# Modulation blocks moved between stages, and the next recurrent round's factors made earlier, in a two-layer hybrid diffusion step

**Trace summary.** How to read it: one execution, slowest core, us unless ns; L and a number is a source line. 1 busy time by engine, 2 the same in 40 slices (tenths; PEclk the granted TensorE clock), 3 DMA queues, 4 the chain that set the end, 5 groups by cost and what they waited for, 6 DMA issues and landing times.

```text
span 2382.3 us, 33138 instructions
## 1 busy us (share of the span) xinstructions
PE 2200.0 (92%) x13296; PEld 1985.7 (83%) x13296; DVE 1113.3 (47%) x1769; ACT 844.2 (35%) x1378; POOL 146.2 (6%) x150
## 2 busy tenths in 40 slices
PE   5999998898888998999989999898988889999997
PEld 3999997755777898999979999895567778899997
DVE  2343344565555445344453433537555554444444
ACT  3332334333224235333343333443422333343333
POOL 1000002001220000000000000300022200100001
PEclk7999999969998999999999999999799999999999
DMA  6554562311001343543235445622100023423422
GB/s 245 212 191 189 212 254 97 116 59 54 4 1 53 129 154 128 216 168 132 100 131 213 175 176 201 230 99 82 55 1 3 1 106 124 151 97 103 153 102 76
DMA packets 43957, 297.35 MB, mean 125 GB/s; under 512 B 4865, under 2 KB 6209, under 8 KB 14529
## 3 DMA queue, kind: packets, MB, share of 16 engines
q1 hardware_dynamic: 42336, 294.83, 33.3%
q10 hardware_dynamic: 1504, 0.95, 0.1%
HBM read 293.24 MB, written 2.52 MB: 124 GB/s over the span
## 4 chain that ended last, share of the span: by engine, by line
PE 84%; DVE 9%; ACT 2%; issue 2%; DVEq 1%; DMA 0%; ACTq 0%; POOLq 0%; SPq 0%
PE ps L409 21%; PE ps L410 21%; PE ps L411 21%; PE ps L712 3%; PE ps L838 3%; PE ps L452 3%; PE ps L776 2%; PE ps L643 2%; DVE w_lo L1129 1%; PE ps L612 1%; PE ps L718 1%; PE ps L461 1%; PE ps L695 1%; ACT w_hi L902 1%; PE ps L625 1%
## 5 line engine op out<-in xcount | busy, mean ns | idle before, releaser
L1129 DVE TENSOR_TENSOR w_lo<-ring,w_hi 128x1024 fp32r<-128x1024 f32 (+3 forms) x408 | 454.9, 1117 | 867.3 <-ACT w_hi L902 867.0
L902 ACT ACTIVATE w_hi<-ring 128x1024 fp32r<-128x1024 f32 (+3 forms) x408 | 395.1, 970 | 804.9 <-PE ps L411 631.3
L409 PE MATMUL ps<-hA_hi,w_hi 128*128 128x384 f32 x1776 | 612.5, 345 | 55.2 <-DVE hA_lo L1115 46.7
L410 PE MATMUL ps<-hA_lo,w_hi 128*128 128x384 f32 x1776 | 603.3, 340 | 0.0
L411 PE MATMUL ps<-hA_hi,w_lo 128*128 128x384 f32 x1776 | 603.1, 340 | 0.0
L409 PEld LDWEIGHTS ps<-hA_hi,w_hi 128*128 128x128 f32 x1776 | 339.2, 191 | 84.8 <-issue 74.2
L410 PEld LDWEIGHTS ps<-hA_lo,w_hi 128*128 128x128 f32 x1776 | 339.4, 191 | 0.3
L411 PEld LDWEIGHTS ps<-hA_hi,w_lo 128*128 128x128 f32 x1776 | 338.9, 191 | 0.0
L409 PE MATMUL ps<-hid_hi,w_hi 128*128 128x384 f32 x704 | 237.0, 337 | 0.0
L410 PE MATMUL ps<-hid_lo,w_hi 128*128 128x384 f32 x704 | 236.6, 336 | 0.0
L411 PE MATMUL ps<-hid_hi,w_lo 128*128 128x384 f32 x704 | 236.6, 336 | 0.0
(11 more groups left out here) (235 smaller groups left out, 2513.0 us busy)
## 6 DMA issues: line engine op xcount, KB each, us to landing
ring<-wstream SPq DMA_DIRECT2D x224, 1024.0 KB, 4.8
ring<-wstream SPq DMA_DIRECT2D x64, 704.0 KB, 4.2
small<-small_d SPq DMA_DIRECT2D x2, 3976.0 KB, 14.1
const<-const_d SPq DMA_DIRECT2D x1, 2056.0 KB, 9.1
x<-x_d SPq DMA_DIRECT2D x1, 1536.0 KB, 14.6
out_y<-x SPq DMA_DIRECT2D x1, 1536.0 KB, 5.1
const<-const_d SPq DMA_DIRECT2D x1, 387.0 KB, 3.4
out_k<-big ACTq DMA_DIRECT2D x2, 128.0 KB, 2.2
```

What stands on the lines that cost most here:

```text
L409: mm(out, stat_[0], mov[0], start=start, stop=False)
L410: mm(out, stat_[0], mov[1], start=False, stop=False)
L902: A(w_hi[:, m % 2, 0:c1 - c0], ring[:, slot, c0:c1], ACT.Copy).then_inc(hi_ready.sem, 1)
L1129: v.tensor_tensor(w_lo[:, m % 2, 0:c1 - c0], ring[:, slot, c0:c1], w_hi[:, m % 2, 0:c1 - c0], ALU.subtract).then_inc(split_ready.sem, 1)
```

**Starting point.**

| what | value |
|---|---|
| median of 3 runs | 2377.31 us (2377.27, 2377.31, 2384.89) |
| the profiled execution's own time | 2384.12 us |
| span of the profile | 2382.3 us |
| PE busy | 2200.0 us (92%) |
| DVE, ACT, POOL busy | 1113.3, 844.2, 146.2 us |
| chain that ended last | PE 84%, DVE 9%, ACT 2%, issue 2% |
| mean granted TensorE clock | 0.953 |
| bytes read | 293.24 MB, 124 GB/s over the span |

**Reference program.**

```
mod = silu(cond) @ ada_w + ada_b          # 9 vectors of 1024, for context and for latents
h = rmsnorm(x) * (1 + sc1) + sh1
x += 0.5 * g1 * swiglu_1(h)               # width 2816
h = rmsnorm(x) * (1 + scm) + shm
x += gm * (sum over 3 branches of sigmoid(gate_b) * (branch_b @ w_br)) @ w_o
h = rmsnorm(x) * (1 + sc2) + sh2
x += 0.5 * g2 * swiglu_2(h)
```

**Change tried.** Modulation blocks are placed elsewhere. Layer 0 keeps 11 in `up00`; the other 53 stand in: `mid` (1, ahead of `up01`), the gaps `n1` and `n2` of layer 0 and `n0` and `n1` of layer 1 (4 each), the attention (12 in each layer, one in every second step), the ends of recurrent rounds 0 and 1 of layer 0 (`rw`, 2 each), the gap ahead of the gates of layer 0 (`gn`, 3) and the out projection of layer 0 (5, one after a tile). `up01` and `up10` of layer 0 and `up00` and `up01` of layer 1 have none any more.

`ada_cols` becomes two transposes; VectorE sums their columns (`tensor_reduce`), and the bias is added in `take_mod`. In the prologue the first weight block comes ahead of the last two modulation blocks, and the split, the root and the reciprocal are issued ahead of those blocks' copies. `running_sums` of the next round moves from level 6 to level 3, `decays` into levels 3 and 4, and `factors` is cut in two and moved behind four of the additions in levels 4 to 6; results of levels 1 to 5 go to banks 2 and 3 in place of 4 and 5. The `small` parameters are requested before `down01` and not after it, and GpSimd's bias table waits until the gap `n1` is over.

```diff
+ADA_PT = [
+    {"up00": (8, HALF), "mid": (19, 1), "n1": (20, 4), "attn": (24, 12), "rw": (36, 4), "gn": (40, 3), "out": (43, 5),
+     "n2": (48, 4)},
+    {"n0": (52, 4), "n1": (56, 4), "attn": (60, 12)}]
+PROLOGUE = [("ada", i) for i in range(6)] + [("first", 0)] + [("ada", i) for i in range(6, ADA0)]
...
             def ada_cols(chunk, src, out, slot, behind=0):
                 pe.wait_ge(rows_ready.sem, chunk + 1)
-                pe.wait_ge(mod_done.sem, chunk + 1)
+                pe.wait_ge(mod_done.sem, chunk + 1 - behind)
                 for j in range(2):
-                    last = mm(out[:, 2 * j:2 * j + 2], src[:, j * P:(j + 1) * P],
-                              C("pick"), start=True, stop=True)
+                    last = nc.tensor.transpose(out[:, j * P:(j + 1) * P], src[:, j * P:(j + 1) * P], ident)
...
+            def norm_gap(layer, n, place, at_layer):
+                sumsq(layer, n, parts=(0,))
...
+                for c in range(count + 1):
+                    if c < count:
+                        if c == 1:
+                            pe.wait_ge(down_free.sem, down_free.at(layer, 16 * (1 + n // 2) if n != 2 else 16))
+                        ada_rows(block_of(blocks[c]), ps[:, BUBBLE[c], 0:256])
+                    if c == 0:
+                        sumsq(layer, n, parts=(1,))
+                    if c:
+                        ada_cols(first + c - 1, bubble_rows[c - 1], ps[:, BUBBLE[c - 1], 256:512],
+                                 blocks[c - 1] % SLOTS, c - 1)
...
+            def gap_rows(layer, place):          # ScalarE, called ahead of shift()
+                first, count = ADA_PT[layer].get(place, (0, 0))
+                for c in range(count):
+                    ada_rows(first + c, bubble_rows[c], ps[:, BUBBLE[c], 0:256])
...
# TensorE, attention step n
-                        if step == 1 and j < NEXT[layer]:
-                            pe.wait_ge(mod_done.sem, ADA_AT[layer, "mix"] + j + 1)
-                            ada_rows(block_of(AT[layer]["ada_next"] + j), ps[:, 7, 0:256])
+                    if n % 2 and n // 2 < count:
+                        pe.wait_ge(mod_done.sem, first + n // 2 + 1)
+                        ada_rows(block_of(ada_blocks(layer, "attn")[n // 2]), ps[:, 7, 0:256])
...
# TensorE, recurrence
-                        if m == LEVELS - 1 and rd < 2:
+                        if m == 3 and rd < 2:
                             running_sums(rd + 1)
...
# ScalarE, recurrence
+                        if rd < 2 and m in (3, 4):
+                            decays(rd + 1, (m - 3,))
                     if rd < 2:
-                        decays(rd + 1)
...
# VectorE, recurrence
+                            if rd < 2 and (m, grp) in ((4, 1), (5, 1)):
+                                key_factors(rd + 1, m - 4)
+                            if rd < 2 and (m, grp) in ((5, 0), (6, 0)):
+                                value_factors(rd + 1, m - 5)
...
-                    if rd < 2:
-                        factors(rd + 1)
                     dve.drain()
                     dve.wait_ge(y_psum.sem, y_psum.at(layer, rd + 1))
...
# GpSimd
                 pool.wait_ge(small_landed.sem, small_landed.at(layer, 16))
+                pool.wait_ge(h_ready.sem, h_ready.at(layer, 16))
```

More of the change, by code:

```diff
@@ L807, in _ @@
                     last.then_inc(y_psum.sem, 1)
+                    if rd < 2 and "rw" in ADA_PT[layer]:
+                        first, blocks = ADA_PT[layer]["rw"][0] + 2 * rd, ada_blocks(layer, "rw")[2 * rd:2 * rd + 2]
+                        for c in range(2):
+                            ada_rows(block_of(blocks[c]), ps[:, (6, 1)[c], 0:256])
+                        for c in range(2):
+                            ada_cols(first + c, (rows_third, rows_first)[c], ps[:, (6, 1)[c], 256:512],
+                                     blocks[c] % SLOTS, c)
                 pe.wait_ge(round_done.sem, round_done.at(layer, 3))
@@ L1158, in ffn @@
                 for half in range(2):
[L1159 removed]
+                    name = f"up{f}{half}"
+                    p0, loop = PA[name], name in ADA_PT[layer]
                     for t in range(HALF):
@@ L1188, in ffn, with gap_cols @@
                     split_through(layer, min(p0 + 2 * KT + 1, NPIECE - 1))
+            def gap_cols(layer, place):
+                first, count = ADA_PT[layer].get(place, (0, 0))
+                for c in range(count):
+                    ada_cols(first + c, ps[:, BUBBLE[c], 256:512])
             for c in range(ADA0):
-                ada_cols(c, ps[:, 6 + c % 2, 0:4])
+                if c == ADA0 - 2:
+                    split_through(0, 1)
+                    inverse_root(0, 0)
+                ada_cols(c, ps[:, 6 + c % 2, 0:256])
             for layer in range(DEPTH):
-                split_through(layer, 1)
+                if layer:
+                    split_through(layer, 1)
                 take_mod(layer, 0, 2)
@@ L1431, in _ @@
                         last.then_inc(state_ready.sem, 1)
+                        if "rw" in ADA_PT[layer]:
+                            for c in range(2):
+                                ada_cols(ADA_PT[layer]["rw"][0] + 2 * rd + c, ps[:, (6, 1)[c], 256:512])
                     else:
@@ L1639, in put @@
             v = v.reshape(P, -1)
-            out[AT[layer][name] + i, :, 0:v.shape[1]] = v
+            out[weight_blocks(layer, name)[i], :, 0:v.shape[1]] = v
         def tiles(m):
```

317 lines of the change are left out of this document (208 added, 109 removed).

**Estimate beforehand.** TensorE was taken to end the kernel nearly everywhere, full, waiting or at its lower clock. Savings in the up loops, recurrence and prologue less costs in attention, gaps and out projection gave -41.3 us: 2336 us, range 2306 to 2366.

**Outcome.** Change in run time: -1.8%.

The changed kernel takes 2339.52 us (median of four runs, 2333.39 to 2340.89) where the kernel before took 2380.27 beside it: a ratio of 0.9823, 95% interval 0.9802 to 0.9844. A later set of six runs of the same kernel gave 2338.11 and 0.9817 (0.9786 to 0.9847). The forecast was 2336 us and -41.3; the medians differ by -40.8 and the profiled executions, 2384.12 and 2338.83, by -45.3. So the total came out as forecast. The stages did not all do so, and the interesting part is which of them were off and cancelled.

A forecast was written before the change was run, and what follows sets the result against it.

The forecast's parts named there:

- Blocks out of the loops: Up tiles: four halves without modulation blocks save 63.6 us; one block put back as `mid` costs 1.6.
- Gaps, out projection, prologue, gap before the gates: Separate terms: norm gaps +12.0, out projection +7.0, prologue -7.0, before the gates +3.2; GpSimd's table moved behind the gap -2.0.
- The late fourth block: Norm gaps: the fourth block waits for a freed ring slot, so ScalarE's shift starts 3.0 us late, +12.0 over four.
- the upper bound's reason: Norm gaps: TensorE's clock falls in the wait and the rows take 1.07 us more, 16 in place of 12.0.
- Attention: 24 blocks where there were 9: 15 more at 1.39 less 0.13 us, a price from both clock levels, +18.9.
- the second rival: Attention: dense rows in every second step raise the clock sooner, 18 us won, -59, 2318 us; chance 0.17.
- Projection and preparation: Projection and preparation of the attention: forecast at 0, no change.
- Recurrence: Four round transitions: earlier factors less `rw` blocks and delayed additions, net -8.8 us, bounds -4 and -13.
- the 12.2 of the four waits: Recurrence: factors made earlier remove TensorE's wait of 3.06 us in each of four transitions, 12.2 us gained.
- the 2.0 for additions held up: Recurrence: moved pieces sometimes hold up an addition on VectorE, charged 0.5 us for each transition, 2.0.
- the 1.4 for the `rw` blocks: Layer 0's recurrence: two `rw` blocks per transition take some 3.4 us in a 3.06 wait, about 0.7 delay each, 1.4.
- The rule weighed against the change: Attention: transposes not counting as TensorE activity would lengthen the low-clock stretch and end slower; that rival, 2417 us, chance 0.05.

The follow-up runs named there:

- the second profile: The changed kernel run once more, unaltered, for a second profile of the same instructions; 2338.11 us.
- the kernel with thin rows: Changed kernel with row matmuls of the first six blocks of each attention cut down (32 of 256 columns), loads, copies, transposes and sums kept; 2350.37 us.
- the three experiments built on the kernel before: Kernel before with only running sums, decays and factors moved (0.9944), with constant rows in the attention (1.0029), or with those rows and transposes (1.0064).
- the recurrence part alone: Kernel before with only running sums in level 3 and decays and factors inside the levels, no block moved; 2362.84 us, 0.9944.
- the placement alone: Changed kernel with running sums, decays and factors put back as before, all 53 blocks staying where the change puts them; 2346.67 us, 0.9874.
- The two kernels with rows from constants: Kernel before with row matmuls from constants in the attention's odd steps without a block, 2385.36 us; the same plus two transposes in even steps, 2391.24 us.
- with the late fourth block: Changed kernel with each of the four gaps' fourth block moved: rows behind the first tile, transposes behind the second; 2321.41 us, 0.9777.

**Why the prediction was right, and where it was not.**

*Blocks out of the loops* (-63.6 and +1.6, measured -57.9): right in kind and in every half. `up10` gave 13.93 for 13.9. The 4.1 that are missing are three small things: `up00` of layer 1 ran 1.5 us longer than in the second profile (90.8 and 89.2; a short stretch at the lower clock), `up01` of layer 1 had matmuls 2% further apart (last section), and 0.8 of the 16.3 in `up01` of layer 0.

*Gaps, out projection, prologue, gap before the gates* (+13.2 together, measured +12.9): right one by one, within 0.8 us. The late fourth block was the right mechanism, as the experiment that moves it shows, and its 12 us measure 13.6. In gap `n0`, the upper bound's reason occurs too: the rows behind the wait there take 1.93 us in place of 1.07.

*Attention* (+18.9): the mechanism of the price was right, and 1.39 us for a block lies within the 1.21 to 1.55 at full speed (15 blocks: 18.3 by the second profile, 21.8 by the first). The step that failed is the one beside it, "I take 18.9, the price from rows that contain both levels": it left the stretch at 1.2 GHz as it was. In the profiled pair that stretch shrank from 61.4 us in both layers together to 17.1, and the attentions took 18.0 us less than forecast (-0.3 and not +17.7). This is the second rival, put at 0.17, as a mechanism. It is shown by the kernel with thin rows: take the dense rows out of the first half, and the stretch is longest, 41.0 us in both layers, and ends with the first full set; and in all 24 attentions it ends with a full set. It is not a fixed amount, though. The second profile of the changed kernel had 44.4 us, and its attentions took 135.4 us together, 9.7 more than before, only 8.0 less than forecast. By the means of the table the stretch is 12.6 us a layer shorter; at 0.36 to 0.45 us each that is 4.5 to 5.7 a layer, 9 to 11 in all, so on average about half of the 18.9 is returned. The stretch that a single execution shows is partly chance, and the windows of the one profile before looked like a law because both layers happened to show 27 to 28 us at the lower level.

*Projection and preparation* (0, measured +6.2): also clock (6.8 and 10.2 us at 0.50 in the two layers before, 13.7 in each after), and for the most part not the change. From the last normalised tile to the attention, layer 0 took 110.3 us in the profile before, but 113.5, 111.9 and 114.4 in the three experiments built on the kernel before, against 114.6 in the changed one.

*Recurrence* (-8.8, measured -4.7): the 12.2 of the four waits is exact, the 2.0 for additions held up is about right (rounds 0 and 1 are 1.8 longer with the recurrence part alone), the 1.7 that the first factors gain was not in the forecast, and the 1.4 for the `rw` blocks is 2.3 by the placement alone. That would make -9.8. By the changed kernel's second profile it is -7.9; the first has 2.4 us more in the first round of layer 1 alone (49.7 and 47.3 us from first mask to last copy), part of it at the lower clock. Some 2 us are left unexplained.

So the sum was right in most of its terms, and its closeness is partly luck, errors that offset each other: the attention's clock gave some 18 us more than forecast, and the loops, the recurrence and the preparation 14 us less. The ratio of the medians, from several executions of each kernel and so with less of the clock's chance in it, makes the change -42 us, and the forecast of -41.3 stands.

*The rule weighed against the change.* The Trainium skill, page "TensorE: Matmul & The Clock Gate", section "Part 4: PE-mode transpose", says that transposes do not count as TensorE activity as matmuls do. The change added transposes, and dense rows with them, and the stretch did not get longer; the kernel with thin rows, which kept the transposes, had the longest stretch of all (41.0 us). Both agree with the rule, but neither tests it. The two kernels with rows from constants differ by transposes alone, 10.2 and 30.7 us without them and 10.2 and 3.4 with them: the transposes did not lengthen the stretch there, and one profile of each shows no more than that. The same page's section "Part 1: The HAM clock gate" says that the number of matmuls at the lower clock at the start of a kernel varies from run to run; the two profiles of the changed kernel (3.4 and 13.7, 17.1 and 27.3 us) show such a variation in its middle.

What stays open: what sets the length in a single execution, that is, which full set ends the stretch; the stretches of one kernel in one layer differ by up to 14 us in this case, and the rows were tied to their end and to their mean, not to the length of one.

**What to carry to other kernels.**

A late load costs what stands behind its consumer in the same queue: put the consumer of the last block to land behind the next stage's first tile, where TensorE waits for a split anyway, and most of a loss of 13.6 us is gone. A full busy row does not mean a full clock: price a block at full speed and the clock apart, and where a stretch of small matmuls runs at 1.2 GHz, dense work that has to be done somewhere can pay for itself there (without it in the first half of the attention this kernel was 11 us slower). Before one profile's clock is taken for a rule, look at a second profile; and when a wait is removed by moving work, ask what the moved work releases, and who waits for that.

**What the runs showed of the hardware that was not expected.**

TensorE can be busy for 38 us in a row and stay at 1.2 GHz (thin rows, above). What it did at the rise, there and in all 24 attentions, was a full set of rows, or it had ended one less than 2 us before.

A whole half of 11 up tiles can run 2% slower with TensorE fully busy at clock 1.00. In the changed kernel matmuls of `up01` of layer 1 start 176.7 ns apart on the mean of the window below; in its second profile, and in `up01` of layer 0, it is 173.3. The window of the slow half:

```profile
1358.00:1440.00 82.00, 82.00 (x466) 82.00 (x465) 33.33 (x38) 28.83 (x39) 0.00 (x0) 1.00 0.42 160
```

It is another half in other runs (`up01` of layer 0 with the late fourth block, 84.30 us from its first to its last product in place of 82.71) and costs some 1.6 us there; its cause was not found.
